# Second-block attention: values once per head on 512 queries instead of once per 128-query block

### What does this kernel compute?

```python
s = jnp.einsum('bqhcd,bkhcd->bhcqk', q_blk, k, preferred_element_type=jnp.float32) * scale   # c: 2 sub-heads of 64
p = jax.nn.softmax(s, axis=-1)
p_diff = p[:, :, 0] - lam * p[:, :, 1]
out = jnp.einsum('bhqk,bkhd->bqhd', p_diff.astype(v.dtype), v)                               # 8 heads, v of 128
...
q, k, v, lru_x, lru_g, gate_pre = jnp.split(proj, SPLIT_POINTS, axis=-1)   # lru_x: the recurrent unit's input
```

### What does the change do?

The values of a head are computed once all four query blocks of it are turned: 4 products on 512 queries, in the step of the head's last block plus 3, copied out by one instruction. The turned weights of two whole heads are kept, the second in the SBUF tile `zp`. The rounded `lx` weights, which used four places in two tiles, now have two places in one tile; they are made two jobs ahead instead of four, so that only `lx` jobs 0 and 1 are prepared before the stage, and the rests of jobs 2 to 7 are on GpSimd instead of 4 to 7.

```diff
--- before.py
+++ after.py
@@ -332,7 +332,7 @@
         probs2 = [[gate[:, c, 0:S] for c in range(2)], [krope[:, c, 0:S] for c in range(2)],
                   [v[:, c, :] for c in range(2)]]
         padf = upad[:, :, :].rearrange("p c t -> p (c t)")
-        probsT2 = [padf[:, i * S:(i + 1) * S].rearrange("p (j q) -> p j q", j=QT) for i in range(4)]
+        probsT2 = [x[:, 0:QT * S].rearrange("p (j q) -> p j q", j=QT) for x in (padf, flat_of(zp))]
         tables2 = [trigf[:, i * QT * SUB:(i + 1) * QT * SUB].rearrange("p (j d) -> p j d", d=SUB) for i in range(4)]
         rotary = v[:, 4, :].rearrange("p (f j d) -> p f j d", f=2, d=SUB)
         gain2 = rope_gain[:, :, :].rearrange("p a b -> p (a b)").rearrange("p (x d) -> p x d", d=SUB)
@@ -570,7 +570,7 @@
                   + [((x, m), f"{w}{m // 2}", m % 2) for m in range(DC) for x, w in (("gl", "gl"), ("yl", "lo"))]
                   + [(("out2", m), f"xo{m // 2}", m % 2) for m in range(DC)])
         job_no2 = {x[0]: i for i, x in enumerate(JOBS_2)}
-        EARLY2 = job_no2["lg", 0]
+        EARLY2, LX2 = job_no2["lg", 0], job_no2["lx", 0]
         up2 = [x[:, :, :].rearrange("p c t -> p (c t)")[:, i * D:(i + 1) * D].rearrange("p (k m) -> p k m", k=DC)
                for x in (o_split, zp_split) for i in range(2)]
         up2_late = [x[:, :, :].rearrange("p c t -> p (c t)")[:, 0:D].rearrange("p (k m) -> p k m", k=DC)
@@ -578,7 +578,7 @@
 
         def weight2_up(i):
 
-            return up2[i % 4] if i < EARLY2 else up2_late[i % 2]
+            return up2[i % 4] if i < LX2 else up2[i % 2] if i < EARLY2 else up2_late[i % 2]
 
         def wide_up(i):
 
@@ -589,7 +589,7 @@
 
             return weight2(name, of)[:, :, j * P:(j + 1) * P]
 
-        LOW_BY_POOL = [job_no2["lx", c] for c in range(4, DC)]
+        LOW_BY_POOL = [job_no2["lx", c] for c in range(2, DC)]
 
         def job_done(i):
 
@@ -1196,14 +1196,13 @@
                                               ident)
                 done(ins, ("t2", s))
 
-            def values2(s):
-                hd, i = items2[s]
-                pe.wait_ge(act_evacuated, at(act_evacuated, ("t2", s)))
-                dst = place2_of(("o2", s), act_evacuated, 3, s % 2)
+            def values2(hd):
+                pe.wait_ge(act_evacuated, at(act_evacuated, ("t2", QT * hd + QT - 1)))
+                dst = place2_of(("o2", hd), act_evacuated, 3, hd % 2)
                 for j in range(QT):
-                    ins = nc.tensor.matmul(dst[:, s % 2, 0:P], v2[:, j, hd * P:(hd + 1) * P], probsT2[s % 4][:, j, :],
+                    ins = nc.tensor.matmul(dst[:, hd % 2, :], v2[:, j, hd * P:(hd + 1) * P], probsT2[hd % 2][:, j, :],
                                            start=(j == 0), stop=(j == QT - 1))
-                done(ins, ("o2", s))
+                done(ins, ("o2", hd))
 
             for s in range(STEPS2):
                 if s < len(items2):
@@ -1211,8 +1210,8 @@
                 lx_passes(s)
                 if 2 <= s < len(items2) + 2:
                     turn2(s - 2)
-                if s >= 3:
-                    values2(s - 3)
+                if s >= 3 and items2[s - 3][1] == QT - 1:
+                    values2(items2[s - 3][0])
             jobs[:] = [[x for (slot, part), x in users2.items() if slot == i] for i in range(ACCS)]
             for c in range(DC + LAG):
                 if c < DC:
@@ -1535,7 +1534,7 @@
                     elif i == EARLY2 + 1:
                         act.wait_ge(psum_filled, at(psum_filled, ("t2", len(items2) - 1)))
                     else:
-                        act.wait_ge(psum_filled, at(psum_filled, job_done(i - (4 if i < EARLY2 else 2))))
+                        act.wait_ge(psum_filled, at(psum_filled, job_done(i - (4 if i < LX2 + 2 else 2))))
                     upper(weight2_up(i), columns2(name, j), ("wup",) + label)
 
             def h_upper(c, of):
@@ -1849,7 +1848,8 @@
                     if g == 0:
                         pair_turned(PAIRS - BEHIND + pair)
                 for j in range(2):
-                    weights2_upper(2 * DC + 4 + 2 * g + j)
+                    if 2 * DC + 4 + 2 * g + j < LX2 + 2:
+                        weights2_upper(2 * DC + 4 + 2 * g + j)
 
             act.wait_ge(dve_made, at(dve_made, "lam_sums"))
             made(nc.scalar.activation(small[:, 10:12], small[:, 8:10], ACT.Exp), "lam_exp")
@@ -1866,27 +1866,27 @@
                                                    bias=rt[:, 0, b:b + 1], accum_out=rt[:, 0, 4 + b:5 + b])
                     evacuated(ins, ("s2", s))
                 for c in background2_at(s):
-                    if job_no2["lx", c] + 4 < EARLY2:
-                        weights2_upper(job_no2["lx", c] + 4)
+                    if job_no2["lx", c] + 2 < EARLY2:
+                        weights2_upper(job_no2["lx", c] + 2)
                 if s == STEPS2 - 4:
                     weights2_upper(EARLY2)
                 if 2 <= s < len(items2) + 2:
                     src = result2(("t2", s - 2)).rearrange("p (j q) -> p j q", j=QT)
-                    if s >= 6:
-                        act.wait_ge(psum_filled, at(psum_filled, ("o2", s - 6)))
-                    evacuated(nc.scalar.activation(probsT2[(s - 2) % 4], src, ACT.Copy), ("t2", s - 2))
-                if s >= 3:
-                    hd, i = items2[s - 3]
-                    result2(("o2", s - 3))
-                    evacuated(nc.scalar.activation(q2[:, hd, i * P:(i + 1) * P],
-                                                   acc[:, 3, (s - 3) % 2, 0:P], ACT.Copy), ("o2", s - 3))
+                    hd, i = items2[s - 2]
+                    if hd >= 2 and i == 0:
+                        act.wait_ge(psum_filled, at(psum_filled, ("o2", hd - 2)))
+                    evacuated(nc.scalar.activation(probsT2[hd % 2][:, :, i * P:(i + 1) * P], src, ACT.Copy), ("t2", s - 2))
+                if s >= 3 and items2[s - 3][1] == QT - 1:
+                    hd = items2[s - 3][0]
+                    result2(("o2", hd))
+                    evacuated(nc.scalar.activation(q2[:, hd, :], acc[:, 3, hd % 2, :], ACT.Copy), ("o2", hd))
             weights2_upper(EARLY2 + 1)
             act.wait_ge(dve_made, at(dve_made, "neg_abs"))
             made(nc.scalar.activation(decay[:, 1, :], decay[:, 1, :], ACT.Exp), "lam_e")
             def output_squares(c):
                 if c >= 2:
                     act.wait_ge(psum_filled, at(psum_filled, ("oss", c - 2)))
-                act.wait_ge(act_evacuated, at(act_evacuated, ("o2", len(items2) - 1)))
+                act.wait_ge(act_evacuated, at(act_evacuated, ("o2", HEADS - 1)))
                 made(nc.scalar.activation(tmp[c % 2], q2[:, c, :], ACT.Square), ("sqo", c))
 
             for c in range(2):
@@ -2561,7 +2561,7 @@
                 if u % 2:
                     weights2_lower(u + 3)
                     weights2_lower(u + 4)
-            for i in range(2 * DC + 4, 2 * DC + 12):
+            for i in range(2 * DC + 4, LX2 + 2):
                 weights2_lower(i)
 
             for i in range(2):
@@ -2681,7 +2681,7 @@
 
             for m in range(DC):
                 if m == 0:
-                    dve.wait_ge(act_evacuated, at(act_evacuated, ("o2", len(items2) - 1)))
+                    dve.wait_ge(act_evacuated, at(act_evacuated, ("o2", HEADS - 1)))
                 if m:
                     lru_unit(2 * m)
                     lru_unit(2 * m + 1)
@@ -3052,8 +3052,8 @@
                 mark(pool_made, ("wlow",) + label)
 
             for c in range(DC):
-                if c < 4:
-                    weights2_lower(job_no2["lx", 4 + c])
+                if c + 2 < DC:
+                    weights2_lower(job_no2["lx", c + 2])
                 if c == 0:
                     pool.wait_ge(dve_made, at(dve_made, "lru_pad"))
                 else:
```

### What did one profiled run look like?

How to read it: one execution, slowest core, us unless ns; L and a number is a source line. 1 busy time by engine, 2 the same in 40 slices (tenths; PEclk the granted TensorE clock), 3 DMA queues, 4 the chain that set the end, 5 groups by cost and what they waited for, 6 DMA issues and landing times.

```text
span 1906.2 us, 27569 instructions
## 1 busy us (share of the span) xinstructions
PE 1809.4 (95%) x11244; PEld 1537.3 (81%) x11244; DVE 1177.9 (62%) x1702; ACT 888.8 (47%) x1443; POOL 343.3 (18%) x223
## 2 busy tenths in 40 slices
PE   6999999999999999999999999889989988999993
PEld 6988788999998788999999766755568866877873
DVE  5565544554366544455675588586764447888886
ACT  5425433333334433334343455356542245777772
POOL 3332222001243222001100275300010001101001
PEclk9999999999999999999999999999989988999997
DMA  6212101223212202133222210212143257999994
GB/s 180 73 50 72 62 24 45 90 88 111 92 56 72 67 23 67 47 116 113 82 78 89 67 45 23 67 44 94 61 166 110 89 175 260 394 398 400 397 392 185
DMA packets 156104, 241.44 MB, mean 127 GB/s; under 512 B 9594, under 2 KB 101019, under 8 KB 155979
## 3 DMA queue, kind: packets, MB, share of 16 engines
q1 hardware_dynamic: 148602, 212.88, 32.4%
q0 software_dynamic: 4464, 16.25, 2.3%
q10 hardware_dynamic: 2912, 10.55, 1.4%
HBM read 223.41 MB, written 16.25 MB: 126 GB/s over the span
## 4 chain that ended last, share of the span: by engine, by line
PE 76%; DVE 10%; ACT 5%; DMA 4%; issue 3%; POOL 1%; SPq 0%; ACTq 0%; POOLq 0%; DVEq 0%
PE acc L842 31%; PE acc L1084 8%; PE acc L1339 8%; PE acc L1109 7%; PE acc L951 4%; PE acc L1015 3%; DMA ring<-in_w_expert_down 3%; PE acc L992 2%; PE acc L1173 2%; PE acc L1187 1%; PE acc L1204 1%; PE acc L859 1%; PE acc L1003 1%; DVE v L2510 1%; PE acc L1195 1%
## 5 line engine op out<-in xcount | busy, mean ns | idle before, releaser
L842 PE MATMUL acc<-h_split,ring_split 128*128 128x264 f32 x1088 | 308.3, 283 | 0.0
L842 PEld LDWEIGHTS acc<-h_split,ring_split 128*128 128x128 f32 x1088 | 204.3, 188 | 0.0
L842 PE MATMUL acc<-h_split,qk_split 128*128 128x264 f32 x384 | 109.7, 286 | 0.0
L842 PE MATMUL acc<-ring_split,qk_split 128*128 128x264 f32 x384 | 108.7, 283 | 0.0
L1109 PE MATMUL acc<-ring_split,h_split 128*128 128x256 f32 x384 | 107.9, 281 | 0.0
L842 PE MATMUL acc<-h_split,krope_split 128*128 128x264 f32 x320 | 94.0, 294 | 3.8 <-ACT latent L1688 2.4
L3088 POOL DMA_INDIRECT latent<-h_rows,rows_of x16 | 30.4, 1903 | 367.3 <-PE acc L1325 209.8
L842 PE MATMUL acc<-ring_split,krope_split 128*128 128x264 f32 x320 | 90.8, 284 | 0.0
L2159 DVE TENSOR_TENSOR ring_split<-ring,o_split 128x1024 fp32r<-128x1024 f32 (+1 forms) x32 | 44.8, 1416 | 72.6 <-ACT o_split L1499 72.5
L2964 POOL TENSOR_TENSOR latent<-latent 128x528 f32<-128x528 f32 x18 | 26.8, 1491 | 313.3 <-ACT latent L1494 312.9
L2159 DVE TENSOR_TENSOR ring_split<-ring,qk_split 128x1024 fp32r<-128x1024 f32 (+1 forms) x56 | 59.6, 1070 | 34.3 <-ACT qk_split L1499 34.1
(11 more groups left out here) (575 smaller groups left out, 5827.9 us busy)
## 6 DMA issues: line engine op xcount, KB each, us to landing
ring<-in_w_in SPq DMA_DIRECT2D x64, 1024.0 KB, 5.2
ring<-in_w_expert_gate SPq DMA_DIRECT2D x13, 2048.0 KB, 11.3
ring<-in_w_expert_up SPq DMA_DIRECT2D x12, 2048.0 KB, 11.9
ring<-in_w_expert_down SPq DMA_DIRECT2D x11, 2048.0 KB, 12.5
ring<-in_w_out SPq DMA_DIRECT2D x12, 1024.0 KB, 5.1
hres<-in_w_expert_down SPq DMA_DIRECT2D x5, 2048.0 KB, 11.7
hres<-in_w_expert_up SPq DMA_DIRECT2D x4, 2048.0 KB, 12.3
y_rows<-gate ACTq DMA_DIRECT2D x16, 512.0 KB, 6.3
```

The source lines that it names most:

```text
L842: ins = nc.tensor.matmul(dst[0:rows_, half, 0:HALF], w[:, k, :], x[:, c], start=(k == 0 and i == 0), stop=(k == last and i == 2), skip_gro ...
```

### What were the times without the change?

| | |
|---|---|
| median of 3 | 1910.48 us (1908.19 to 1915.56) |
| profiled execution | 1908.02 us, its span 1906.2 us |
| TensorE matmul (PE) busy | 1809.4 us, 95% |
| VectorE (DVE) busy | 1177.9 us, 62% |
| ScalarE (ACT) busy | 888.8 us, 47% |
| GpSimd (POOL) busy | 343.3 us, 18% |
| chain that ended last, PE share | 76% |
| attention values, L1204, 256 matmul instructions | first start 1087.2 us, last 1203.0 us |

### What did the forecast say?

The prediction took TensorE to bound the attention steps, VectorE close behind. Its terms, -1 -2.5 +3 +2 = +1.5 us on 1910.5 us, gave 1912 us, range 1904 to 1918 us.

### What happened to the run time?

Run time went up by 0.55%.

The changed kernel takes 1920.88 us (median of 19, 1915.78 to 1927.67), the kernel before, in 19 executions beside it, 1909.03 us. The ratio is 1.0055, 95% interval 1.0043 to 1.0066: 0.55% slower, outside the forecast range. The profiled execution has a span of 1917.1 us against 1906.2 us.

The account below looks back on a forecast made before the run.

Parts of the forecast that it names:

- Where the limit lies: Second block's attention steps: TensorE sets the pace at 3.98 us a step, VectorE close behind, busy 13.49 of 15 us.
- What fewer, longer products save: Values on 512 queries: 3.4 us a head instead of 3.56 us, saving TensorE about 1 us in all.
- The gain at the opening, 2.5 us: Stage opening: two weight roundings, 2.36 us, leave VectorE ahead of the first maximum, worth about 2.5 us.
- The price of the uneven steps: Attention steps: uneven work costs 0.5 us a head over six heads, 3 us, and 2 us over two late heads.
- the lag: VectorE over three short steps: 1.5 us behind, more than the two-step distance and two score buffers hide wholly.
- ScalarE was written off: Attention steps: ScalarE saves copies, but is busy only 8.42 of 15 us, so the saving is worth nothing.
- The last head's values fill time in which TensorE waited: End of the stage: the last head's values all stand there, but fill earlier TensorE waiting; no separate size given.
- strongest way to a slower end: All eight heads: each values burst stalls scores, maximum and exponential 1.5 to 2 us, about 1922 us; chance of slower 0.09.

### Why was the prediction wrong?

**Where the limit lies: right.** The prediction read the attention stage before the change as bound by TensorE, in steps of 3.98 us, with VectorE close behind. The kernel before had TensorE busy for 88.00 of 88 us between 1087 and 1175 us.

**What fewer, longer products save: right.** It said that the values of a head would cost 3.4 us instead of 3.56 us, about 1 us in all, because the streamed columns stay the same. Measured: 3.44 us a head. (It took 0.17 us off a pair as its drain; the 1.06 us it started from is the timeline's record of eight products, 128 columns each, which the chain of waits counts as 0.89 us.)

**The gain at the opening, 2.5 us: wrong.** It held that two weight rests (the weights less their rounded part, 2.36 us) taken off VectorE ahead of the first maximum shorten the stage. The maxima did come earlier (VectorE began its second at 1076.0 us, before at 1078.1 us). But VectorE then idled 2.36 us for the first recurrent-input job, whose 24 passes on TensorE ended at 1079.7 us, and its first weighing took 2.74 us instead of 0.75 us while GpSimd made a weight rest (from 1080.94 to 1083.58 us). The first turn came 1.1 us later after the first scores than before, and the same 12.4 us (11.3 us before) show when the values' part of the change is taken back. What failed here is the reading that what opens the chain also limits it: a second path of nearly the same length lay beside.
The Trainium skill, SBUF — State Buffer, section "Who interferes with whom", says that a VectorE instruction with two SBUF inputs contends with a GpSimd instruction that reads SBUF, and that the ports they share are an exclusive lock. By that rule the weighing could read only once GpSimd's rest was done, and the trace agrees: the rest ended at 1083.58 us, the weighing 0.55 us later.

**The price of the uneven steps: right in kind, far too small.** This is the step on which the forecast failed. With all values of a head in one step, the other steps are short for TensorE and not for VectorE; the prediction priced that at 0.5 us for each of six heads and 1 us for each of two, 5 us. Measured: 1.6 us for each of four steady heads (17.53 against 15.92 us), 3.4 us up to the end of the first head's values, and 7.0 us over the last three heads (of which 1.7 us are a lower granted clock), in all 16.5 us for the stage with all its terms. That is the term that decided. Its error has a reason: it compared VectorE's work per step (3.58 us) with TensorE's (3.09 us) and took most of the lag to be hidden by the distance of two steps. It did not follow the ring: block of values, next scores, VectorE's three maxima and two weighings, ScalarE's exponential, rounding and copy, turn, next block. Nothing in that ring overlaps, and it is 17.53 us long. ScalarE was written off because it is busy only 8.42 of 15 us; yet its rounding of 0.95 us lay on the ring in every early head, and moving it behind the copies, with nothing made cheaper, brought three of the four steady heads down to 15.8 us and the whole to 1913.9 us (one steady head stayed at 17.35 us, through VectorE's work alone).

**The last head's values fill time in which TensorE waited: in part.** The last block of values (3.71 us) stands at the end of the stage. Behind it, in the third job of the next projection, TensorE's wait for a weight rest fell by 2.3 us, before (first line) and after (second line):

```profile
1218.50 0.76 PE L1084 MATMUL acc<-h_split,trig_split 128*128 128x512 f32 x1 [4.05 <-DVE ring_split L2159]
...
1233.75 0.47 PE L1084 MATMUL acc<-h_split,trig_split 128*128 128x512 f32 x1 [1.74 <-DVE ring_split L2159]
```

The way there was not the one it named. VectorE makes that rest after a row of instructions on 128x16 numbers, most of which take 0.17 us; before, seven of them took 0.43 to 1.32 us while GpSimd ran a convolution beside. With the later last block the convolution had started 6.7 us ahead of the row instead of 3.8 us, and only three took so long, so the row was 2.6 us shorter (8.75 instead of 11.37 us). That it was the convolution's lead is read from the traces and not tested. The other late heads, with two recurrent-input passes a step, gained nothing: there VectorE was busy 11.13 of 15 us against 14.13 us before.

**The main cause.** The changed kernel is slower (1920.9 against 1909.0 us, ratio 1.0055) because the values of a whole head stand in one 3.44 us block ahead of the next scores on an in-order TensorE. Spreading the same four products over four steps, with their copy out behind the last of them and every other part of the change kept, gave 1905.8 us against 1908.2 us for the kernel before on the same chip (ratio 0.9992, interval 0.9977 to 1.0006); putting the whole block behind the next scores gave 1910.6 us (1.0013); taking the values' part back gave 1908.8 us (1.0002). The prediction had this as its strongest way to a slower end, each burst of values stalling the loop by 1.5 to 2 us in all eight heads, about 1922 us. The kind is what came; that its number lies so near 1920.9 us is partly luck, as the stage lost 16.5 us, unevenly over the heads, and 5.4 us came back behind it.
The Trainium skill, PSUM — Partial Sum Buffer, section "Engine vs sequencer instructions", says that matmuls start and end in program order. The traces agree: the scores never passed the block, and started 3.43 us after it did (1118.54 to 1121.97 us).

**What the stage lost and the rest gave back.** The stage lost 16.5 us in the profiled execution, and the next projection behind it gained 5.4 us, a term that the prediction did not have. Read in one profiled execution of each kernel:

| kernel | first scores to next projection, us | the next projection, us | wait for the weight rest, us |
|---|---|---|---|
| before | 132.0 | 341.9 | 4.05 |
| changed | 148.5 | 336.5 | 1.74 |
| products spread over four steps | 134.2 | 336.8 | 1.75 |
| values' part taken back | 133.2 | 341.0 | 4.04 |
| roundings behind the copies | 141.8 | 336.5 | 1.77 |
| block behind the next scores | 139.5 | 336.6 | 1.74 |

So the gain goes with the values on 512 queries, whose last head stands whole at the end in all four kernels that have it, and not with a slower stage: the spread kernel has it too. It hides part of what the stage still loses: 2.2 us with the products spread and 7.5 us with the block behind the next scores, which the whole times of these two do not show. 2.3 us of the gain are the wait. The rest is mostly clock, by an estimate from the granted clocks: one less the granted clock, times the length, added up over ten windows of that stretch, is 8.3 us before and 8.4 us with the values' part taken back, and 5.0 us in each of the other four. Why the clock is higher there stays open. So does how much of the first head's 3.4 us comes from the opening and how much from the block.

### What carries over to other kernels?

Merging small products of a pipelined loop into one block does not only ask whether they cost less; it asks what stands behind the block in the same queue. If another engine lives on that, issue its input first or keep the block in pieces: the pieces here cost 0.86 us each whether they stood together or spread. And when two engines are both within 10% of full, compare the length of the ring of waits (here 17.53 us) with the period of the loop (here 15.92 us), and not the sums of work.

An engine that is half idle can still own a link of the ring. Put what nobody waits for soon (here the rounding of weights needed four steps later) behind what somebody waits for now.

### What did the runs show of the hardware?

A VectorE instruction on 128x2 numbers took 0.17 us alone, but 1.53 us when GpSimd's subtraction of 128x1024 had begun before it (VectorE from 1118.19 us, GpSimd from 1117.36 to 1119.70 us, both ending together). A recurrent-input weight rest took 2.34 us on GpSimd and 1.18 us on VectorE (2.36 us for two), so moving it took more of GpSimd's time than it freed of VectorE's, and some of it came back as VectorE's waiting.

Four scores on 64 rows took 1.06 us before, 1.08 us behind a block, and the block itself took 3.44 us behind the turns and 3.63 us behind the scores. For the values, the columns set the time (3.44 us a head against 3.56 us) and the count of instructions (64 instead of 256) hardly did.
